# The feed-forward part of a streaming encoder layer with 21 raw and 9 high-part weight slots in place of 19 and 11, and shorter look-ahead

**Profile.** How to read it: one execution, slowest core, us unless ns; L and a number is a source line. 1 busy time by engine, 2 the same in 40 slices (tenths; PEclk the granted TensorE clock), 3 DMA queues, 4 the chain that set the end, 5 groups by cost and what they waited for, 6 DMA issues and landing times.

```text
span 330.9 us, 5551 instructions; the slowest of 8 cores (324.6 to 330.9 us)
## 1 busy us (share of the span) xinstructions
PE 312.0 (94%) x1679; PEld 223.3 (68%) x1679; DVE 233.4 (71%) x348; ACT 204.1 (62%) x314; POOL 39.1 (12%) x66
## 2 busy tenths in 40 slices
PE   5999999999999999999899999999999999979980
PEld 3777788888888879887566876555555555565440
DVE  0786597987748477405979567978878858578870
ACT  3684685636455586426878567789584755574442
POOL 3021004134470112200000000000000000000000
PEclk9999999999969999999999999999999999999996
DMA  6999621576947484329999996699999999999401
GB/s 148 308 332 309 240 69 59 131 183 198 247 128 241 150 244 141 129 83 273 316 343 332 330 336 229 187 290 336 330 338 322 304 332 330 341 313 335 151 1 38
DMA packets 22204, 78.14 MB, mean 236 GB/s; under 512 B 2828, under 2 KB 2844, under 8 KB 21920
## 3 DMA queue, kind: packets, MB, share of 16 engines
q1 hardware_dynamic: 21184, 75.47, 72.1%
q0 software_dynamic: 992, 2.33, 2.2%
HBM read 75.83 MB, written 1.96 MB: 235 GB/s over the span
## 4 chain that ended last, share of the span: by engine, by line
PE 72%; DMA 7%; DVE 6%; ACT 6%; SPq 5%; issue 3%; ACTq 0%; DVEq 0%
PE ps L625 30%; PE ps L626 15%; DMA w_raw<-stream 6%; SPq L532 4%; PE ps L619 4%; PE ps L676 3%; PE ps L679 3%; PE ps L693 3%; ACT w_hi L1111 3%; DVE w_lo L1415 2%; PE ps L644 1%; PE ps L646 1%; PE ps L645 1%; DMA x_raw<-x_by_feature 1%; DVE conv L1713 1%
## 5 line engine op out<-in xcount | busy, mean ns | idle before, releaser
L1415 DVE TENSOR_TENSOR w_lo<-w_raw,w_hi 128x1024 fp32r<-128x1024 f32 x118 | 142.1, 1238 | 38.8 <-ACT w_hi L1111 37.5
L1111 ACT ACTIVATE w_hi<-w_raw 128x1024 fp32r<-128x1024 f32 (+1 forms) x119 | 119.2, 1045 | 28.5 <-DMA w_raw<-stream 27.3
L625 PE MATMUL ps<-w_hi,xt_hi 128*76 128x512 f32 (+1 forms) x88 | 37.2, 427 | 0.0
L625 PE MATMUL ps<-w_hi,xt_lo 128*76 128x512 f32 (+1 forms) x88 | 32.8, 378 | 0.0
L625 PE MATMUL ps<-w_lo,xt_hi 128*76 128x512 f32 (+1 forms) x88 | 25.6, 377 | 0.0
L619 PE MATMUL ps<-w_raw,xt 128*76 128x512 f32 (+1 forms) x48 | 20.7, 556 | 0.0
L625 PEld LDWEIGHTS ps<-w_hi,xt_lo 128*76 128x76 f32 x88 | 12.8, 145 | 8.0 <-issue 2.8
L625 PEld LDWEIGHTS ps<-w_hi,xt_hi 128*76 128x76 f32 x88 | 12.8, 145 | 8.0 <-issue 2.8
L626 PE MATMUL ps<-x_hi,w_hi 128*128 128x288 f32 x64 | 17.3, 298 | 0.0
L626 PE MATMUL ps<-x_lo,w_hi 128*128 128x288 f32 x64 | 17.3, 297 | 0.0
L626 PE MATMUL ps<-mem_hi,w_hi 128*128 128x256 f32 x64 | 17.0, 300 | 0.0
(11 more groups left out here) (332 smaller groups left out, 640.2 us busy)
## 6 DMA issues: line engine op xcount, KB each, us to landing
w_raw<-stream SPq DMA_DIRECT2D x133, 512.0 KB, 13.5
x_raw<-x_by_feature SPq DMA_DIRECT2D x8, 288.0 KB, 8.7
cst<-constants SPq DMA_DIRECT2D x1, 1448.0 KB, 15.8
mem_raw<-mem_by_feature SPq DMA_DIRECT2D x1, 1024.0 KB, 21.2
conv_a<-a_tok POOLq DMA_DIRECT2D x5, 152.0 KB, 6.9
w_raw<-stream SPq DMA_DIRECT2D x2, 256.0 KB, 5.6
x_own_sb<-x_own POOLq DMA_DIRECT2D x1, 304.0 KB, 10.2
g_fin<-g_final POOLq DMA_DIRECT2D x1, 304.0 KB, 9.5
```

The costliest lines, as they stand in the source:

```text
L625: return mm(out, x, w, start=start, stop=stop, skip_group_check=shared) if moves else (mm(out, w, x, start=start, stop=stop, skip_group_ch ...
L1111: return nc.scalar.activation(out, x, ACT.Copy, scale=scale)
L1415: return nc.vector.tensor_tensor(out, x, f32(hi), ALU.subtract)
```

**Timings so far.**

| what | value |
|---|---|
| time, median of 3 runs | 333.18 us (332.1 to 333.23) |
| the profiled execution's own time | 332.42 us |
| its span on the slowest core (core 7) | 330.9 us |
| spans of the 8 cores | 324.6 to 330.9 us |
| TensorE busy with matmuls | 312.0 us, 94% |
| VectorE busy | 233.4 us, 71% |
| ScalarE busy | 204.1 us, 62% |
| a weight unit | 512 KB; median issue to landing 13.5 us over the whole kernel |
| HBM rate over the span | 235 GB/s mean; 320 to 330 GB/s from 220 to 300 us |

**Reference program.**

```python
up = rmsnorm(x, g_ffn) @ w_up
a, b = up[..., :D_FF], up[..., D_FF:]
a_ext = jnp.concatenate([conv_hist.astype(a.dtype), a], axis=1)
conv = conv_b + sum(a_ext[:, j:j + T] * conv_w[j] for j in range(CONV_W))
x = x + (jax.nn.silu(conv) * b) @ w_down
```

**Patch.** The feed-forward part has 21 raw slots (two more, in the place of the high-part slots 9 and 10) and 9 high-part slots (from unit 66 on there were 11). The look-ahead `WIDE_HI` goes from 8 units to 6, and that of the last three chunks from 7, 6, 6 to 6, 5, 5. The arithmetic is unchanged.

```diff
--- before.py
+++ after.py
@@ -51,17 +51,17 @@
 S_ORDER = list(range(TS - MS_, TS)) + list(range(TS - MS_ - HIST, TS - MS_)) + list(range(TS - MS_ - HIST))
 
 
-RAW_SLOTS = {0: 8, 42: 15, 76: 19}
-HI_SLOTS = {0: 7, 36: 9, 66: 11}
+RAW_SLOTS = {0: 8, 42: 15, 76: 21}
+HI_SLOTS = {0: 7, 36: 9}
 RAW_FROM, RAW_MORE = list(RAW_SLOTS)[1:]
-HI_FROM, HI_MORE = list(HI_SLOTS)[1:]
+HI_FROM = 36
 
 LEAD, WIDE_LEAD = 4, 6
-WIDE_HI = 8
+WIDE_HI = 6
 
 WARM = 16
 
-TURN_LEAD = [WIDE_HI] * (NC - 3) + [7, 6, 6]
+TURN_LEAD = [WIDE_HI] * (NC - 3) + [6, 5, 5]
 GATE_LEAD = [3] + [5] * (NC - 4) + [4, 3, 2]
 
 
@@ -397,10 +397,10 @@
         more_raw(RAW_SLOTS[0] + 6, RAW_SLOTS[RAW_FROM])
         assert here[0] <= end_a, (here[0], end_a)
         here[0] = at["mk_own"]
-        more_raw(RAW_SLOTS[RAW_FROM], RAW_SLOTS[RAW_MORE])
+        more_raw(RAW_SLOTS[RAW_FROM], RAW_SLOTS[RAW_MORE] - 2)
         assert here[0] <= end_a - 4 * 1024
         here[0] = at["mq_tok"]
-        w_hi += [place(f"w_hi{s}", [P, 1024], F32R) for s in range(HI_SLOTS[HI_FROM], HI_SLOTS[HI_MORE])]
+        more_raw(RAW_SLOTS[RAW_MORE] - 2, RAW_SLOTS[RAW_MORE])
         assert here[0] <= end_k
 
         ps = ctx.enter_context(nc.psum_tensor("ps", [P, 8, 512], F32))
@@ -1122,8 +1122,6 @@
 
                         act.wait_ge(sc_exp, HEADS)
                         act.wait_ge(early_stored, 16 * 4)
-                    if n == HI_MORE:
-                        act.wait_ge(ms_done, 2)
                     cols = slice(512 if n == 0 else 0, 1024)
                     copy(w_hi[hi_slot(n)][:, cols], w_raw[raw_slot(n)][:, cols]).then_inc(weight_hi_ready, 1)
                 at_unit[0] = max(at_unit[0], min(upto, NU))
```

**Estimate beforehand.** The prediction took TensorE as busy without a gap until about 293 us beside a full-rate weight stream, with about 3 us of idle to win near the end. 2.0 - 1.0 + 0.5 = 1.5 us less gave 331.7 us, range 329.7 to 334.2.

**After the run.** The edit cost 0.71% of the run time.

The changed kernel takes 335.18 us (median of 4 runs, 334.63 to 335.73), the kernel before 332.96 us (4 runs, 332.1 to 333.23). The ratio is 1.0071, 95% interval 1.0045 to 1.0097: the change costs 0.7%, some 2.2 us of the median. The two profiled executions differ by more, 335.73 against 332.42 us, with spans of 334.2 us (core 2) and 330.9 us (core 7).

The account below looks back on a forecast made before the run.

Parts of the forecast that it names:

- the term of 1 us given back: With one unit less prepared, TensorE meets the convolution sooner; 1 us of the gain counted as given back.
- The gain of 2.0 us ahead of the fifth chunk's transposes: Before the fifth chunk's transposes: fourth chunk's silu and fifth's copies come 1.6 us or more sooner, removing most of TensorE's 2.00 us idle.
- The slots: Two more raw slots let SyncE issue seven units at once after 204 to 208 us; stream 0.5 us earlier.
- The sum: The forecast's terms added: 2.0 - 1.0 + 0.5 = 1.5 us less, 333.2 to 331.7 us.
- The way to slower: Needed low part starts only after the fifth chunk's convolution; TensorE stops 2.5 us, not 0.81: 335 us. Slower by over 0.5%: 0.16.

**Why the prediction was wrong.**

The forecast was 331.7 us, within 329.7 to 334.2; the measured time is 335.18 us, beside 332.96 us before.

For each weight unit ScalarE makes a high part and VectorE a low part, in order, and TensorE cannot multiply the unit to the end without the low part. The look-ahead is how many units both engines prepare before they turn to a chunk's own work (copies, convolution, silu, product).

**The main cause.** The look-ahead of the last three chunks is one unit shorter, and in those chunks no weight unit is prepared between the taps of the convolution. Each shorter look-ahead puts one low part, 1.15 us in a row of four (4.62 us), behind a convolution and what follows it, about 5 us. Behind the fifth convolution TensorE already waited for VectorE before (0.81 us). With these three numbers alone changed the kernel took 335.06 us beside 333.15, ratio 1.0070 (1.0043 to 1.0097), as much as the whole change with 1.0071. On the slowest core of the whole change TensorE's longest wait for a low part rose from 0.81 to 2.58 us; the stretch from the fifth chunk's transposes to the last low product rose from 25.2 to 28.4 us on the slowest core and by 2.0 to 4.4 us on each core against the same core before. The Trainium skill, VectorE: DVE Perf Modes, section The TRN2 errata, puts a float32 `tensor_tensor` add of N elements at (N+151)/0.96 ns; for N = 1024 that is an estimate of 1.22 us, and the trace agrees for the subtraction here, with 1.21 to 1.23 us for nearly all that stand alone.

**The step that failed most** is the term of 1 us given back, for TensorE meeting a convolution with one unit less prepared. It measured 2.0 us of waits, and on the slowest core 1.1 us more with the clock. The waits of TensorE in the stretch are 0.81 + 0.34 = 1.15 us before and 0.29 + 2.59 + 0.27 = 3.15 us, both on core 7; there the clock of the changed kernel stays at 1.00, and its stretch of 27.3 against 25.2 us is nearly the same step. On cores 1, 2 and 6, where the clock fell after the stop, the stretch is 28.4 us, 1.1 us more. The prediction had no term for the clock. One trace of each kernel points to the clock as the smaller part of the loss: with the fifth chunk's look-ahead back at 6 in the changed kernel it fell on one core of eight in place of six, and the ratio was still 1.0062.

**The gain of 2.0 us ahead of the fifth chunk's transposes** failed too. The forecast took it that one unit less prepared lets ScalarE come to the fourth chunk's silu, and so to the copies that these transposes wait for, 1.6 us sooner. The chain was read rightly up to the convolution, which starts at 287.61 in place of 290.21 us on the slowest cores. But the silu comes at 293.25 in place of 293.35 us, and VectorE stands still for 2.95 us before it. Counted through the units of the two kernels, ScalarE has to prepare every unit up to 121 before this silu in both: the one unit that the shorter look-ahead takes off here is 122, which is multiplied directly and needs no preparing. The last unit before the silu, and the silu, of ScalarE before the change (core 7):

```profile
292.05 1.06 ACT L1111 ACTIVATE w_hi<-w_raw 128x1024 fp32r<-128x1024 f32 x1 [0.62 <-DMA w_raw<-stream]
293.35 0.45 ACT L1376 ACTIVATE silu<-conv 128x296 f32<-128x296 f32 x1 [0.24 <-DVE conv L1713]
```

and the last unit before it after the change (core 2):

```profile
292.29 1.06 ACT L1111 ACTIVATE w_hi<-w_raw 128x1024 fp32r<-128x1024 f32 x1 [0.83 <-DMA w_raw<-stream]
```

The wait ahead of the transposes went from 2.00 to 1.43 us on the slowest cores, and four of eight cores have it in both kernels. On average over the cores the transposes start at 292.7 us in both. ScalarE's shorter waits for landings (13.3 to 24.4 us on the eight cores before, 5.4 to 14.7 after) are no sign of this gain: with the last three look-aheads alone shortened they are 13.9 to 21.9 us, with the first three alone 6.7 to 15.8 us, and the latter made the kernel no faster.

**The slots** were forecast at 0.5 us. With them alone the kernel took 331.80 us beside 331.89, ratio 1.0002 (0.9982 to 1.0022). From 220 to 290 us the stream moves 322 to 329 GB/s on the eight cores before and 327 to 330 with the slots alone, at a DMA share of 0.99 or more in both, so there was little rate left for more slots to win. (On the slowest core before, single stretches of 2 to 10 us from 220 to 300 us show 307 to 340 GB/s, a wider band than the 320 to 330 that the forecast took; a unit of 512 KB then takes 1.5 to 1.7 us.) A gain of 0.5 us would be 0.15%, inside the interval: the runs neither show nor exclude it.

**The sum** with what was measured on the slowest cores is 0.6 us gained ahead of the transposes, 3.2 us lost in the stretch behind them and nothing that shows from the slots: 2.6 us slower, between the 2.2 us of the medians and the 3.3 us between the two profiled executions.

**The way to slower** that the forecast named in one sentence, with 2.5 us in place of 0.81 and 335 us, is what happened, at 2.58 us and 335.18 us. Slower by over 0.5% was given 0.16. The wait was foreseen rightly. That the time agrees to 0.2 us is in part luck, as the sentence had only the fifth chunk's stop: this number alone costs 0.27%, and the rest came with the other two look-aheads and the clock. The row for it was at hand: before the change TensorE already waited 0.81 us for the low part behind the fifth convolution. A wait that exists already means no slack at this point, and a unit moved behind the convolution costs at once, so slower deserved the larger chance.

**The first guess after the result**, that the fifth chunk's look-ahead alone was the cause, was also too narrow. The fifth chunk's number alone costs 0.27%, and putting it back in the changed kernel leaves 0.62%: the long wait then falls apart into waits of 1.01, 0.80 and 0.76 us. The early chunks take no part that shows (ratio 1.0010, 0.9986 to 1.0035, with them alone at 6 in place of 8): they have low parts between the taps, and TensorE has no wait from 210 to 280 us in the trace of any of these kernels.

What stays open: what the fourth and the sixth chunk's look-ahead cost each alone, and whether the kernel with all shorter look-aheads and the old slots, at 1.0091 (1.0056 to 1.0127), is truly slower than the changed one at 1.0071; the intervals overlap.

**What to carry to other kernels.**

Where one engine prepares data for another and also has blocks of its own, look-ahead is the number of prepared units that cover the longest such block; shorten it only where the consumer has no wait behind that block, and read this from its waits and not from the mean busy share (VectorE is 71% busy over the kernel before, and still TensorE waits 3.15 us for it in the last 27 us of the changed one). Before a wait is booked as a gain, follow it to the next gate in the same engine's order and count which units stand before that gate: here the unit taken off was one that needs no preparing, so the gate stayed where it was and only the idle time changed its place. When a slack is moved between two places, change each alone: here the slots and the early look-ahead did nothing that can be measured, and three numbers carried the whole loss.

**What the runs showed of the hardware that was not expected.**

A stop of TensorE of about 2 us can cost over 1 us more in clock. With the fifth chunk's look-ahead alone shortened, five cores had the same stop of 1.9 us. On three of them the clock stayed at 1.00 and the stretch took 25.67 us; on the other two it took 27.26 and 27.28 us, 1.6 us more. The stretch is again the one from the fifth chunk's transposes to the last low-part product. This is core 6 of that kernel (window and its us; busy us and instructions of TensorE's matmuls, its weight loads, VectorE, ScalarE, GpSimd; granted clock, DMA share, GB/s):

```profile
300.00:304.00 4.00, 2.08 (x8) 0.84 (x7) 2.71 (x6) 2.79 (x4) 0.00 (x0) 1.00 1.01 329
304.00:308.00 4.00, 4.00 (x14) 2.55 (x15) 4.00 (x4) 2.14 (x3) 0.00 (x0) 0.57 0.65 223
308.00:312.00 4.00, 4.00 (x16) 2.00 (x15) 3.16 (x11) 0.49 (x2) 0.00 (x0) 1.00 0.02 7
```

TensorE is idle for about half of the first window, with the clock at its upper level of 2.4 GHz, and busy in all of the second, in which the granted clock is 0.57, mostly the lower level of 1.2 GHz. The Trainium skill, TensorE: Matmul & The Clock Gate, section What's actually happening, says that the gate follows how busy the engine has been recently, and the trace agrees in the order of events. The length of the stop does not decide alone: stops of 2.6 us left two cores of the changed kernel at 1.00, and the 2.00 us stop of the kernel before left its clock at 1.00. In the changed kernel six of eight cores lost clock, in the kernel before none. What decides, no run here shows.

Nor does every fall cost time. With the look-ahead of the first three chunks alone shortened, core 4 had a stop of 2.00 us ahead of the fifth chunk's transposes, and its clock fell behind it:

```profile
294.69 0.46 PE L1029 MATMUL ps<-cst,a_tok 76*128 76x76 f32 x4 [2.00 <-ACT b_tok L1111]
296.00:300.00 4.00, 4.00 (x23) 3.90 (x23) 4.00 (x6) 1.12 (x3) 0.00 (x0) 0.65 0.99 352
```

From these transposes to the last low-part product the core took 25.18 us, as did core 0 of the same kernel with its clock at 1.00 throughout. Core 0 waited 0.8 and 0.3 us in that stretch and core 4 not at all: the slower products took the place of waits for VectorE. In the changed kernel TensorE has already stood still for 2.6 us when the clock falls, and there the stretch is longer by 1.1 us.
